# The g and b of the first two layer norms: eight short VectorE operations per norm in place of long GpSimd operations, and the residual scale moved into the accumulator sum

## The edit

The scale ALPHA is no longer multiplied into `resid` by an operation of its own; the instruction that adds an accumulator now multiplies `resid` by ALPHA times a unit (4 for the feed-forward parts, whose accumulators lack a factor 0.25; 1 for the mixer) and adds the accumulator as it is, so that the sum is in that unit, and the EPS of the norm is scaled by its square. GpSimd's function `residual`, called three times, is gone. In its place VectorE multiplies `resid` by g and adds b, in four column chunks of 512 for both token tiles, so eight operations of 128 x 1024 per norm. In the mixer one of them follows each of the slots 10 to 17; in the first chunk of the second feed-forward part the eight follow the slots 10 to 15. The waits on `resid_ready` count one less.

```diff
+FFN_UNIT = 4.0
+UNIT = (FFN_UNIT, 1.0, FFN_UNIT)
...
                 if f == 1:
-                    sp.wait_ge(resid_ready, 3)
+                    sp.wait_ge(resid_ready, 2)
                     load_ln(2)
...
+                    if peel and f == 1 and s >= 10:
+                        for step in ((0,), (1, 2), (3,), (4,), (5, 6), (7,))[s - 10]:
+                            residual(1, step)
...
-            def add_chunk(f, i, c, scale, n_slots, slot0, acc0):
+            def residual(which, step):
+
+                c, part = divmod(step, 2)
+                if step == 0:
+                    wait_filled(dve, T[("x", "mix" if which == 0 else 1, 7)])
+                    dve.wait_ge(ln_nat_loaded, 32 * (which + 1))
+                v = resid[:, :, c * COLS:(c + 1) * COLS]
+                w = ln_nat[:, part, c * COLS:(c + 1) * COLS].unsqueeze(1).broadcast_to([P, TILES, COLS])
+                ins = nc.vector.tensor_tensor(v, v, w, (ALU.mult, ALU.add)[part])
+                if step < 2 * OUT_CHUNKS - 1:
+                    link(ins)
+                else:
+                    ins.then_inc(resid_ready, 1)
+
+            def add_chunk(f, i, c, unit, n_slots, slot0, acc0):
...
-                nc.vector.scalar_tensor_tensor(resid[:, :, cs], acc_pair(pair), scale, resid[:, :, cs], ALU.mult,
+                nc.vector.scalar_tensor_tensor(resid[:, :, cs], resid[:, :, cs], ALPHA * unit, acc_pair(pair), ALU.mult,
                                                ALU.add).then_inc(acc_emptied[pair], 1)
...
-                link(nc.vector.scalar_tensor_tensor(v, o, 0.25, v, ALU.mult, ALU.add))
+                link(nc.vector.scalar_tensor_tensor(v, v, ALPHA * FFN_UNIT, o, ALU.mult, ALU.add))
...
-                nc.vector.tensor_scalar(ln_s[:, 0, :], mv[:, :, 1], EPS, None, ALU.add).then_inc(var_ready, 1)
+                nc.vector.tensor_scalar(ln_s[:, 0, :], mv[:, :, 1], EPS * UNIT[which] ** 2, None, ALU.add) \
+                    .then_inc(var_ready, 1)
...
                 if 2 <= pos < 10:
                     x_pairs("mix", pos - 2)
+                if 10 <= pos < 10 + 2 * OUT_CHUNKS:
+                    residual(0, pos - 10)
...
-            def residual(which):
-
-                wait_filled(pool, T[("x", 0, 7) if which == 0 else ("x", "mix", 7) if which == 1 else ("x", 1, 7)])
-                if which == 0:
-                    nc.gpsimd.tensor_scalar(resid[:, :, :], resid[:, :, :], ALPHA, None, ALU.mult).then_inc(resid_ready, 1)
-                    return
-                pool.wait_ge(ln_nat_loaded, 32 * which)
-                link(nc.gpsimd.tensor_scalar(ln_nat[:, :, :], ln_nat[:, :, :], ALPHA, None, ALU.mult))
-                for tile in range(TILES):
-                    link(nc.gpsimd.tensor_tensor(resid[:, tile, :], resid[:, tile, :], ln_nat[:, 0, :], ALU.mult))
-                link(nc.gpsimd.tensor_tensor(resid[:, 0, :], resid[:, 0, :], ln_nat[:, 1, :], ALU.add))
-                nc.gpsimd.tensor_tensor(resid[:, 1, :], resid[:, 1, :], ln_nat[:, 1, :], ALU.add).then_inc(resid_ready, 1)
...
-            residual(0)
-            residual(1)
...
-            residual(2)
```

More of the change, by code:

```diff
@@ L617, in _ @@
                 if pos == 32:
-                    sp.wait_ge(resid_ready, 2)
+                    sp.wait_ge(resid_ready, 1)
                     for v, w in enumerate((ck_w2, cv_w2)):
@@ L763, in _ @@
                         p_ = UNITS[name[1]][1]
-                        act.wait_ge(resid_ready, 2)
+                        act.wait_ge(resid_ready, 1)
                         nc.scalar.activation(o_dil[p_][:, name[2], :], bank[:, t.bank, :], ACT.Copy) \
@@ L892, in last_chunk_tile @@
                 o = acc[:, 2 * ((down_acc[1] + c) % 2) + tile, :]
-                link(nc.vector.scalar_tensor_tensor(v, o, 0.25, v, ALU.mult, ALU.add))
+                link(nc.vector.scalar_tensor_tensor(v, v, ALPHA * FFN_UNIT, o, ALU.mult, ALU.add))
                 link(nc.vector.bn_stats(stats[:, tile, c, :], v))
                 link(nc.vector.bn_aggr(mv[:, tile, :], stats[:, tile, :, :]))
-                nc.vector.tensor_scalar(ln_s[:, 0, at], mv[:, tile, 1:2], EPS, None, ALU.add).then_inc(var_ready, 1)
+                nc.vector.tensor_scalar(ln_s[:, 0, at], mv[:, tile, 1:2], EPS * FFN_UNIT ** 2, None, ALU.add) \
+                    .then_inc(var_ready, 1)
                 dve.wait_ge(std_ready, n)
@@ L914, in down @@
             def down(f):
-                dve.wait_ge(resid_ready, 1 if f == 0 else 3)
-                if f == 0:
+                if f == 1:
+                    dve.wait_ge(resid_ready, 2)
+                else:
+                    wait_filled(dve, T[("x", 0, 7)])
                     with dve.Fori(0, 2) as i:
@@ L921, in down @@
                             if s % DOWN_SLOTS == DOWN_SLOTS - 1:
-                                add_chunk(0, i, s // DOWN_SLOTS, 0.25, DOWN_SLOTS, down_slot[0], down_acc[0])
+                                add_chunk(0, i, s // DOWN_SLOTS, FFN_UNIT, DOWN_SLOTS, down_slot[0], down_acc[0])
                     return
@@ L929, in down @@
                         if s % DOWN_SLOTS == DOWN_SLOTS - 1 and (i, s) != (1, 2 * DOWN_SLOTS - 1):
-                            add_chunk(1, i, s // DOWN_SLOTS, 0.25, DOWN_SLOTS, down_slot[1], down_acc[1])
+                            add_chunk(1, i, s // DOWN_SLOTS, FFN_UNIT, DOWN_SLOTS, down_slot[1], down_acc[1])
             def layer_norm(which):
@@ L1194, in _ @@
                     if c == 0:
-                        dve.wait_ge(resid_ready, 2)
+                        dve.wait_ge(resid_ready, 1)
                     add_chunk_static(c)
```

## The computation

```python
DEEPNORM_ALPHA = (2 * DEPTH) ** 0.25          # DEPTH = 1

def _layer_norm(x, g, b):
    mu = jnp.mean(x, -1, keepdims=True)
    var = jnp.mean(jnp.square(x - mu), -1, keepdims=True)
    return (x - mu) * lax.rsqrt(var + LN_EPS) * g + b

def _swiglu(x, w_gate, w_up, w_down):
    return (jax.nn.silu(x @ w_gate) * (x @ w_up)) @ w_down

h = x
h = _layer_norm(ALPHA * h + 0.5 * _swiglu(h, ffn1...), ln_ffn1_g, ln_ffn1_b)
h = _layer_norm(ALPHA * h + _mixer(h, w_in, ...),      ln_mix_g,  ln_mix_b)
h = _layer_norm(ALPHA * h + 0.5 * _swiglu(h, ffn2...), ln_ffn2_g, ln_ffn2_b)
```

## Baseline

| | before |
|---|---|
| time, median of 3 runs | 2341.22 us (2339.74 to 2344.0) |
| span of the profiled execution (the profile gives no other time of it) | 2340.8 us |
| TensorE matmul busy | 2271.0 us, 97% |
| VectorE busy | 1274.9 us, 54% |
| ScalarE busy | 955.7 us, 41% |
| GpSimd busy | 177.0 us, 8% |
| DMA | 419.72 MB, mean 179 GB/s |
| chain that ended last | TensorE 94%, VectorE 4%, ScalarE 1%, issue 1% |

### Profiler output for the unedited kernel

How to read it: one execution, slowest core, us unless ns; L and a number is a source line. 1 busy time by engine, 2 the same in 40 slices (tenths; PEclk the granted TensorE clock), 3 DMA queues, 4 the chain that set the end, 5 groups by cost and what they waited for, 6 DMA issues and landing times.

```text
span 2340.8 us, 27742 instructions
## 1 busy us (share of the span) xinstructions
PE 2271.0 (97%) x10293; PEld 1856.9 (79%) x10293; DVE 1274.9 (54%) x1153; ACT 955.7 (41%) x1095; POOL 177.0 (8%) x67
## 2 busy tenths in 40 slices
PE   9999999999999698999999999997999999999997
PEld 7888888878887587888888888866888888878885
DVE  5555545544444747575675456556555455544445
ACT  4344344433333444443344444352444444433333
POOL 1000000000000523030150000004000000000001
PEclk9999999999999799999999999998999999999998
DMA  7656656655555356655455566644566565566553
GB/s 254 198 179 198 189 186 190 187 170 189 188 180 185 92 170 198 192 148 170 144 164 152 171 195 203 197 142 132 183 192 190 182 195 181 183 216 188 187 188 126
DMA packets 221174, 419.72 MB, mean 179 GB/s; under 512 B 14896, under 2 KB 23856, under 8 KB 220336
## 3 DMA queue, kind: packets, MB, share of 16 engines
q1 hardware_dynamic: 221104, 418.78, 57.4%
HBM read 416.63 MB, written 2.10 MB: 179 GB/s over the span
## 4 chain that ended last, share of the span: by engine, by line
PE 94%; DVE 4%; ACT 1%; issue 1%; DMA 0%; ACTq 0%; SPq 0%; DVEq 0%
PE acc L420 30%; PE acc L422 30%; PE acc L421 29%; DVE w_lo L406 2%; PE bank L455 1%; PE bank L1491 1%; DVE act_lo L866 1%; PE bank L1444 1%; PE bank L1344 0%; PE bank L1465 0%; ACT w_hi L401 0%; PE acc L1541 0%; PE acc L1542 0%; PE acc L1543 0%; PE bank L1448 0%
## 5 line engine op out<-in xcount | busy, mean ns | idle before, releaser
L406 DVE TENSOR_TENSOR w_lo<-raw,w_hi 128x1024 fp32r<-128x1024 f32 x776 | 995.4, 1301 | 623.9 <-ACT w_hi L401 617.0
L401 ACT ACTIVATE w_hi<-raw 128x1024 fp32r<-128x1024 f32 x776 | 810.1, 1058 | 911.8 <-PE acc L422 869.6
L420 PE MATMUL acc<-w_hi,act_hi 128*128 128x512 f32 x2240 | 896.1, 400 | 39.6 <-DVE act_lo L866 35.2
L422 PE MATMUL acc<-w_hi,act_lo 128*128 128x512 f32 x2240 | 879.8, 393 | 0.0
L421 PE MATMUL acc<-w_lo,act_hi 128*128 128x512 f32 x2240 | 878.0, 392 | 0.0
L420 PEld LDWEIGHTS acc<-w_hi,act_hi 128*128 128x128 f32 x2240 | 424.1, 189 | 129.1 <-DVE act_lo L866 38.5
L422 PEld LDWEIGHTS acc<-w_hi,act_lo 128*128 128x128 f32 x2240 | 423.9, 189 | 92.3
L421 PEld LDWEIGHTS acc<-w_lo,act_hi 128*128 128x128 f32 x2240 | 424.6, 190 | 84.9
L422 PE MATMUL acc<-w_hi,hT_lo 128*128 128x512 f32 x704 | 280.9, 399 | 0.0
L421 PE MATMUL acc<-w_lo,hT_hi 128*128 128x512 f32 x704 | 277.4, 394 | 0.0
L420 PE MATMUL acc<-w_hi,hT_hi 128*128 128x512 f32 x704 | 276.2, 392 | 0.9 <-DVE hT_lo L855 0.9
(11 more groups left out here) (191 smaller groups left out, 998.9 us busy)
## 6 DMA issues: line engine op xcount, KB each, us to landing
raw<-in_ffn_w_gate_dram SPq DMA_DIRECT2D x176, 512.0 KB, 4.5
raw<-in_ffn_w_up_dram SPq DMA_DIRECT2D x176, 512.0 KB, 4.4
raw<-in_ffn_w_down_dram SPq DMA_DIRECT2D x176, 512.0 KB, 4.0
raw<-in_w_in_dram SPq DMA_DIRECT2D x176, 512.0 KB, 3.8
raw<-in_w_o_dram SPq DMA_DIRECT2D x32, 512.0 KB, 5.1
raw<-in_w_branch_a_dram SPq DMA_DIRECT2D x16, 512.0 KB, 4.9
raw<-in_cmp_k_w_dram SPq DMA_DIRECT2D x8, 512.0 KB, 4.1
raw<-in_cmp_v_w_dram SPq DMA_DIRECT2D x8, 512.0 KB, 4.8
```

The source lines that it names most:

```text
L401: nc.scalar.activation(w_hi[:, r, :], raw[:, r, :], ACT.Copy).then_inc(hi_done, 1)
L406: nc.vector.tensor_tensor(w_lo[:, r, :], raw[:, r, :], w_hi[:, r, :].bitcast(F32), ALU.subtract).then_inc(lo_done, 1)
L420: nc.tensor.matmul(o, ah, hi, start=first and k == 0, stop=False)
L422: mm = nc.tensor.matmul(o, al, hi, start=False, stop=last and k == SLOT_KT - 1)
```

## A guess before measuring

TensorE was taken to bound the kernel, starved behind the first two norms. Savings of 20.5, 19.7 and 1.4 us, together 41.6, less 1 us for new waits, left 40.6 saved: 2300.6 us, range 2295 to 2308.

## Measured

The edit saved 1.8% of the run time.

| | before | after |
|---|---|---|
| time, median of 4 runs | 2342.61 us (2339.74 to 2344.19) | 2300.26 us (2298.61 to 2301.04) |
| ratio | | 0.982, 95% interval 0.9808 to 0.9832 |
| span of the profiled execution | 2340.8 us | 2298.0 us (its own time 2299.77 us) |
| GpSimd busy | 177.0 us | 105.0 us |
| VectorE busy | 1274.9 us | 1246.2 us |

The account below looks back on a forecast made before the run.

Parts of the forecast that it names:

- the sum: Whole kernel: 20.5 us at the first norm, 19.7 at the second and 1.4 initially, 41.6 together, less 1 for waits.
- TensorE starves for VectorE's operands behind the norms: Right behind the first two norms: GpSimd holds up VectorE, one subtraction taking 9.16 us beside its scaling against 1.23 before.
- The size per norm: Slots 4 to 7 at the first two norms: ending earlier by 20.5 us at the first, 19.7 at the second.
- the 2 us: Slots 4 to 7 behind a norm: 2 us left for the chain of rounding and subtracting between them.
- The initial scaling: Start of the kernel: it costs the 1.4 us that TensorE sat idle from 30 to 40 us.
- The new VectorE operations: Mixer and second feed-forward part: sixteen of 1.23 us each; they fit, a 2.8 us lag covered by ready slots.
- The 1 us: Allowance for new waits from the added VectorE operations: 1 us, leaving 40.6 us saved.
- The way to slower: VectorE's long times are not GpSimd's doing and persist; sixteen pieces add 19.7 us, giving 2361 us; slower had chance 0.02.
- that the work has to leave GpSimd: Behind the first two norms: off GpSimd, its chain of long operations should release slots 4 to 7 of the next matrix.

## Review

### Why the prediction was right

The prediction was 2300.6 us, from a gain of 40.6; measured were 2300.26 us and 42.4. That the times agree to 0.3 us is in part luck: the gain was 1.8 us larger than forecast, and the kernel before, with one run more, had a median 1.4 us higher than the one the sum started from. The main cause of the gain: in the kernel before, GpSimd's long operations on SBUF shut VectorE out of its subtractions of two SBUF operands just where TensorE waits for them, about 20 us behind each of the first two norms. With long GpSimd operations put back into the changed kernel, in the first norm only and on a buffer that nothing else uses, the time went from 2300.26 to 2319.8 us and that norm from 37.45 to 56.69 us. So it is the running operation that shuts VectorE out, not the data.

Point by point:

- That TensorE starves for VectorE's operands behind the norms, and VectorE because of GpSimd, held. TensorE waited 35.2 us in eight waits on `act_lo` before and 5.2 us after.
- The size per norm, 20.5 and 19.7 us, came from giving the last four of the eight slots 2.6 us each, TensorE's own pace, and 2 us for the chain of rounding and subtracting, 12.4 us together. In the first norm of the changed kernel the first of the four starts at 782.41 and the accumulator is copied at 795.37, so they took 13.0 us. The slots came 3.2 to 3.3 us apart, with a wait of 0.2 to 0.3 us for operands ahead of the last three, and the 2 us nearly covered that. Gained were 20.1 and 20.8 us in the two norms.
- The initial scaling was put at 1.4 us, TensorE's idle time from 30 to 40 us. That window is now full (10.00 us busy instead of 8.61). Only 0.6 us had arrived at the first norm; the first load of x kept TensorE waiting 2.5 us in the profile after, 1.5 in the one before.
- The new VectorE operations were said to fit into VectorE's idle time, with 1 us allowed for new waits. They fit: without fourteen of them the kernel took 2299.88 us. The 1 us was not needed.
- From the first norm's end to the second norm 1.25 us were gained that the sum did not have. The granted clock there, 0.93 from 815 to 825 us before and 1.00 after, may stand for about 0.7 us of it (an estimate: 0.07 of 10 us); the rest was not traced.
- The way to slower (the stall stays, and the new operations come on top, 2361 us) needed VectorE's long times to have another source. That the long times came back with GpSimd's operations on foreign data, and were gone without them, excludes it.

One step was too broad, though no term of the sum hangs on it: that the work has to leave GpSimd. With the old work on GpSimd, unchanged but cut into pieces of 128x512, the kernel took 2298.67 us, as fast as the changed one. So the length of one GpSimd operation counted, and not the amount of work on GpSimd. In the stretch where TensorE needs slots 5 to 7 only the pieces of the scaling ran there, though; that pieces with two inputs would do no harm in it is not shown. The folding of the scale was not the main part either: alone, with g and b left on GpSimd in operations of 128x2048, it brought 10.5 us of the 42, since beside each of the four operations that remained one subtraction still lasted about 5 us in place of 1.2 or 0.7.

### What to carry to other kernels

Where a VectorE operation with two SBUF inputs takes a multiple of its usual time, look for a long GpSimd operation beside it, even one on unrelated data and on an engine that is busy for 8% of the span. In this kernel a long GpSimd operation held up at most one VectorE operation, for up to the rest of its own time (7.9 us in the case of the 10.5 us scaling). What that costs depends on what the waiting engine has ready: the scaling of the same length left TensorE idle for 1.4 us at the start of this kernel, and behind a norm it and the operations after it cost 20. Cutting GpSimd's operations short, or giving the work to an engine with idle time as pieces between its urgent operations, both removed it here.

### What was not expected of the hardware

A GpSimd scaling of 128x512 (median 1.49 us) did not lengthen VectorE's subtractions (1.23 us), while one of 128x4096 made one last 9.16 us. The order was the same: both times the subtraction began 0.74 us after the scaling, at 784.03 behind 783.29 with the long one, at 781.50 behind 780.76 in the kernel with short pieces on GpSimd (timelines of GpSimd and VectorE):

```profile
780.76 1.50 POOL L1630 TENSOR_SCALAR ln_nat<-ln_nat 128x512 f32<-128x512 f32 x1 [737.45 <-PE bank L455]
...
781.50 1.23 DVE L406 TENSOR_TENSOR w_lo<-raw,w_hi 128x1024 fp32r<-128x1024 f32 x1 [1.03 <-ACT w_hi L401]
```

Between these two scalings it is the length that differs. At 128x512 the kind of operation counts as well: beside pieces with two inputs a subtraction lasted 2.0 us. Why the short scaling does no harm is open.

The same code also enters a norm at two speeds. Behind the dummy matmuls that precede a norm's first slot, TensorE ran that slot partly at the 1.2 GHz level in some profiles and wholly at 2.4 GHz in others: the granted clock was 0.51 from 769.3 to 772.3 us in the changed kernel, and 1.00 from 767.4 to 770.3 in the one with short pieces on GpSimd. Matmuls of slot 0 and the first of slot 1, timeline of TensorE, in the changed kernel and in the other:

```profile
767.83 0.50 PE L425 MATMUL acc<-w_hi,act_hi 128*128 128x512 f32 x1 [1.88 <-DVE act_lo L874]
...
770.15 0.63 PE L427 MATMUL acc<-w_hi,act_lo 128*128 128x512 f32 x1
...
772.57 0.56 PE L425 MATMUL acc<-w_hi,act_hi 128*128 128x512 f32 x1
```

```profile
767.45 0.50 PE L420 MATMUL acc<-w_hi,act_hi 128*128 128x512 f32 x1 [1.88 <-DVE act_lo L866]
...
770.68 0.48 PE L420 MATMUL acc<-w_hi,act_hi 128*128 128x512 f32 x1
```

From slot 0 to slot 1 it is 4.74 us in the one and 3.23 in the other, 1.5 us apart, behind the same 1.88 us of waiting. In the second norm it was the other way round (38.50 us in the kernel with short pieces, 36.84 in the changed one). A difference of 1.5 us in one norm of one profile is therefore no sign of what a change does here.
